# The decay rates of the gated delta rule, computed inside the stage of the heads instead of in a stage ahead of it

### Which function is being tuned?

```python
qkv = jax.nn.silu(_causal_conv(jnp.concatenate([gq, gk, gv], axis=-1), conv_w))
...
beta = jax.nn.sigmoid(gb.astype(F32_2))
log_decay = -jnp.exp(a_log.astype(F32_2)) * jax.nn.softplus(ga.astype(F32_2) + dt_bias.astype(F32_2))
o_g = _gated_delta_rule_chunked(q_g, k_g, v_g.reshape(b, s, GDN_HEADS, GDN_DV), log_decay, beta)
...
# in _gated_delta_rule_chunked
g_cum = jnp.cumsum(g, axis=-1)
decay = jnp.exp(jnp.where(causal, g_cum[..., :, None] - g_cum[..., None, :], -jnp.inf))
k_beta = k * bt[..., None]
q_g = q * jnp.exp(g_cum)[..., None]
k_g = k * jnp.exp(g_last[..., None] - g_cum)[..., None]
```

### What was edited?

The stage `gdn_decays` is gone. Its arithmetic stands at the head of the streams of `mixer_heads`, with the same instructions. On VectorE, the first part (`step_rates`) comes before the taps of head 0 and the second part (`keep_rates`) after the taps of block 1. On TensorE, the four small products (`cumulate`) come between blocks 1 and 2. On ScalarE, the activations come ahead of the first SiLU. The first weight slab is loaded in the second `settle`; the second slab and the tables in `mixer_heads`.

```diff
-def gdn_decays(nc, cst, lg, dt_bias, a_log, tok, w_ahead, first_slabs, tables):
...
+        with stage(nc, carried.all) as (s, block, _):
...
             @block.sync
             def _(sp):
+                for dst, src in zip((dt_bias, a_log), rows):
+                    sp.dma_start(dst[:, :], src.broadcast_to([P, HEADS])).then_inc(s.rates_in, 16)
                 sp.dma_start(par[:, :, :], taps.rearrange("h p b n -> p h (b n)")).then_inc(s.par_in, 16)
+                sp.dma_start(w[:, 1, :, :], slabs[1]).then_inc(s.ahead_in, 16)
+                for table, src in tables:
+                    sp.dma_start(table, src).then_inc(s.tables_in, 16)
                 sp.dma_start(dec[:, :], decay[0]).then_inc(s.dec_in, 16)
...
-                channel(0, 0, 4 * KC)
+                def cumulate():
+                    pe.wait_ge(s.rates_scaled, 1)
+                    for n, a in enumerate((0, 7)):
+                        g = tok[:, a, :, :].rearrange("p c h -> p (c h)")
+                        pe.matmul(ps[:, 0, 32 * n:32 * n + 16], cst("tri_f"), g, start=True, stop=True)
+                        mm = pe.matmul(ps[:, 0, 32 * n + 16:32 * n + 32], cst("ones"), g, start=True, stop=True)
+                    mm.then_inc(s.rates_summed, 1)
+
+                pe.wait_ge(carried.first, 16)
+                channel(0, 0, 2 * KC)
+                cumulate()
+                channel(0, 2 * KC, 4 * KC)
+                pe.wait_ge(s.decays, 1)
                 for h in range(HEADS):
...
+                act.activation(tok[:, 5, :, :], lg[:, :, HEADS:2 * HEADS], ACT.Sigmoid).then_inc(s.beta_ready, 1)
+                softplus_scalar(act, s, du, dv, 1)
+                act.wait_ge(s.rates_in, 32)
+                act.activation(a_log[:, :], a_log[:, :], ACT.Exp).then_inc(s.a_exp, 1)
+                act.wait_ge(s.decays, 1)
+                act.activation(tok[:, 2:5, :, :], tok[:, 2:5, :, :], ACT.Exp).then_inc(s.decays_exp, 1)
                 for b in range(4):
                     silu(0, b)
...
+                step_rates()
                 dve.wait_ge(s.par_in, 16)
                 for b in range(4):
                     for i in range(4):
                         tap(0, b, i)
+                    if b == 1:
+                        keep_rates()
+                dve.wait_ge(s.tables_in, 16 * len(tables))
+                dve.wait_ge(s.beta_ready, 1)
+                dve.wait_ge(s.decays_exp, 1)
+                link(dve.scalar_tensor_tensor(tok[:, 6, :, :], tok[:, 2, :, :], -1.0, tok[:, 5, :, :], ALU.mult, ALU.mult))
...
             settle(nc, cst, (None, None, scat, lambda b, h: ye[:, b, 512 * h:512 * h + 512]), (mod1[0:1, 5 * D:6 * D], a["norm2_post"]), (col_a, col_sh), x1, x2,
-                   (a["norm_mix"], part(mod2, 0, 1), part(mod2, 0, 0)), (a["ab_slab"], 2 * HEADS), wide(2 * HEADS), xT=xmT)
+                   (a["norm_mix"], part(mod2, 0, 1), part(mod2, 0, 0)), (a["ab_slab"], 2 * HEADS), wide(2 * HEADS), xT=xmT, ahead=[(w[:, 0, :, :], a["head_slabs"][0], heads_in.first)])
```

More of the change, by code:

```diff
@@ L2272, in mixer_heads @@
-def mixer_heads(nc, cst, xmT, tok, slabs, taps, decay, rope, norm_w, m, w, blank):
+def mixer_heads(nc, cst, xmT, lg, rows, tok, slabs, taps, decay, rope, norm_w, m, w, blank, tables, carried):
     LEVELS_UP = 7
@@ L2305, in mixer_heads @@
         nothing = sb("mh_nothing", [P, D])
+        dt_bias, a_log = sb("mh_dt_bias", [P, HEADS]), sb("mh_a_log", [P, HEADS])
+        dx, du, dv, dz = (sb(n, [P, CH2, HEADS])[:, :, :] for n in ("mh_dx", "mh_du", "mh_dv", "mh_dz"))
         ps = keep.enter_context(nc.psum_tensor("mh_ps", [P, 8, 512], F32))
-        with stage(nc) as (s, block, _):
+        with stage(nc, carried.all) as (s, block, _):
             both = lambda name: [s.named(f"{name}{k}") for k in range(2)]
@@ L2330, in _ @@
                 sp.wait_ge(s.blanked, 16 * (blank.shape[0] // P))
+                sp.wait_ge(s.tables_in, 16 * len(tables))
             @block.gpsimd
@@ L2353, in token @@
                     t, slot = n % 4, (1 + n // 4) % 2
+                    if h == 0 and n == 0:
+                        pe.wait_ge(s.ahead_in, 16)
                     if t == 0 and 4 * h + n // 4:
@@ L2718, in chain, with step_rates, keep_rates @@
                         dve.tensor_copy(og[:, 0, :], ps[:, 3, 0:DV]).then_inc(s.o_kept, 1)
+                def step_rates():
+                    dve.wait_ge(s.rates_in, 32)
+                    link(dve.tensor_tensor(dx, lg[:, :, 0:HEADS], per_unit(dt_bias[:, :], CH2), ALU.add))
+                    softplus_vector(dve, link, s, dx, du, dv, dz, 1)
+                    dve.wait_ge(s.a_exp, 1)
+                    link(dve.scalar_tensor_tensor(dx, dx, -1.0, per_unit(a_log[:, :], CH2), ALU.mult, ALU.mult))
+                    link(dve.tensor_scalar(du, dx, COARSE, None, ALU.add))
+                    link(dve.tensor_scalar(tok[:, 0, :, :], du, -COARSE, None, ALU.add))
+                    dve.tensor_tensor(tok[:, 7, :, :], dx, tok[:, 0, :, :], ALU.subtract).then_inc(s.rates_scaled, 1)
+                def keep_rates():
+                    dve.wait_ge(s.rates_summed, 1)
+                    cum, tot, cum_rest, tot_rest = (ps[:, 0, 16 * n:16 * n + 16].rearrange("p (c h) -> p c h", h=HEADS) for n in range(4))
+                    link(dve.tensor_copy(tok[:, 1, :, :], cum))
+                    link(dve.tensor_copy(tok[:, 8, :, :], cum_rest))
+                    link(dve.tensor_tensor(tok[:, 2, :, :], tok[:, 1, :, :], cum_rest, ALU.add))
+                    link(dve.tensor_copy(dx, tot))
+                    link(dve.tensor_tensor(tok[:, 3, :, :], dx, tot_rest, ALU.add))
+                    link(dve.tensor_tensor(dx, tot, tok[:, 1, :, :], ALU.subtract))
+                    link(dve.tensor_tensor(du, tot_rest, tok[:, 8, :, :], ALU.subtract))
+                    link(dve.tensor_tensor(tok[:, 4, :, :], dx, du, ALU.add))
+                    dve.sem_inc(s.decays, 1)
+                step_rates()
                 dve.wait_ge(s.par_in, 16)
@@ L3308, in program @@
         late = keep.enter_context(ExitStack())
+        heads_in = Sems(nc, keep)
         with ExitStack() as mixer:
@@ L3344, in program @@
             xmT = keep.enter_context(nc.sbuf_tensor("xmT", [P, KC, SEQ], F32, side="right"))
+            w = late.enter_context(nc.sbuf_tensor("mh_w_ahead", [P, 2, KC, 512], F32, side="right"))
             settle(nc, cst, (None, None, scat, lambda b, h: ye[:, b, 512 * h:512 * h + 512]), (mod1[0:1, 5 * D:6 * D], a["norm2_post"]), (col_a, col_sh), x1, x2,
-                   (a["norm_mix"], part(mod2, 0, 1), part(mod2, 0, 0)), (a["ab_slab"], 2 * HEADS), wide(2 * HEADS), xT=xmT)
+                   (a["norm_mix"], part(mod2, 0, 1), part(mod2, 0, 0)), (a["ab_slab"], 2 * HEADS), wide(2 * HEADS), xT=xmT, ahead=[(w[:, 0, :, :], a["head_slabs"][0], heads_in.first)])
         xe_dram = scratch("xe_dram", (NE * SLOTS + 2 * SEQ, D))
@@ L3358, in program @@
                 masks = lambda name: levels[:, LEVEL_WHERE[name][0]:LEVEL_WHERE[name][1]] if name in LEVEL_WHERE else cst(name)
[L3359 to L3363, removed]
+                mixer_heads(nc, masks, xmT, wide(2 * HEADS), (a["gdn_dt_bias"], a["gdn_a_log"]), tok, a["head_slabs"], a["gdn_taps"], a["ret_decay"],
+                            rope, norm_w[:, :], m, w, xe_dram[0:NE * SLOTS, :],
+                            ((rope[:, :, :, :], a["rope"]), (levels[:, :], a["levels"]), (norm_w[:, :], a["gdn_norm"].broadcast_to([P, DV])),
+                             (route_b, a["route_b"].broadcast_to([P, 20]))), heads_in)
+            late.close()
             gate_of = lambda lo, hi, n: mod2[0:1, 5 * D + lo:5 * D + hi].broadcast_to([n, hi - lo])
```

### Where does the old version spend its time?

How to read it: one execution, slowest core, us unless ns; L and a number is a source line. 1 busy time by engine, 2 the same in 40 slices (tenths; PEclk the granted TensorE clock), 3 DMA queues, 4 the chain that set the end, 5 groups by cost and what they waited for, 6 DMA issues and landing times. The chain is left out here.

```text
span 3533.0 us, 54424 instructions
## 1 busy us (share of the span) xinstructions
PE 3070.6 (87%) x23420; PEld 1647.0 (47%) x23420; DVE 1409.4 (40%) x2936; ACT 999.0 (28%) x1928; POOL 219.5 (6%) x169
## 2 busy tenths in 40 slices
PE   7789998886799999699995877887989899985996
PEld 3455665555655555444442322334455555542432
DVE  3566676676447657600023110103332424333122
ACT  2344444453125565500021000002324242410001
POOL 0222221221000000000000000000000000000001
PEclk9899999998799999799997999998999999996998
DMA  4122222222122221243057999974211121027997
GB/s 178 53 71 79 73 85 69 84 83 66 68 73 68 85 90 42 102 151 119 0 215 321 421 421 421 421 281 161 75 48 51 48 75 48 0 94 290 427 427 309
DMA packets 118063, 546.90 MB, mean 155 GB/s; under 512 B 32209, under 2 KB 35009, under 8 KB 82497
## 3 DMA queue, kind: packets, MB, share of 16 engines
q1 hardware_dynamic: 111776, 524.69, 38.4%
q0 software_dynamic: 3456, 12.58, 1.0%
q10 hardware_dynamic: 2592, 6.16, 0.4%
HBM read 511.74 MB, written 31.65 MB: 154 GB/s over the span
## 5 line engine op out<-in xcount | busy, mean ns | idle before, releaser
L2364 PE MATMUL mh_ps<-mh_w_ahead,xmT 128*128 128x512 f32 x768 | 336.5, 593 | 0.0
L2099 PE MATMUL ex_ps<-ex_ring,ex_xs 128*64 128x512 f32 x896 | 242.8, 630 | 54.5 <-DMA ex_ring<-expert_slabs_in 44.8
L536 PE MATMUL rw_ps<-hT,rw_w 128*128 128x512 f32 (+1 forms) x640 | 264.7, 540 | 9.9 <-PEq L63 5.8
L2364 PEld LDWEIGHTS mh_ps<-mh_w_ahead,xmT 128*128 128x128 f32 x768 | 144.7, 190 | 167.2 <-issue 165.2
L2099 PEld LDWEIGHTS ex_ps<-ex_ring,ex_xs 128*64 128x64 f32 x896 | 81.5, 145 | 205.8 <-issue 203.4
L1315 PE MATMUL sg_ps<-hTp,sg_w 128*128 128x512 f32 x384 | 171.6, 600 | 0.0
L536 PEld LDWEIGHTS rw_ps<-hT,rw_w 128*128 128x128 f32 x640 | 112.4, 194 | 88.7 <-issue 78.2
L2348 PE MATMUL mh_ps<-xmT,mh_w_ahead 128*128 128x512 f32 x256 | 125.1, 623 | 14.8 <-PEq L63 8.6
L2183 DVE TENSOR_TENSOR ex_hid<-ex_hid,ex_ps 128x512 f32<-128x512 f32 x16 | 11.0, 688 | 287.5 <-PE ex_ps L2099 287.5
L3007 PE MATMUL ge_ps<-ge_ring,ge_xs 128*64 128x512 f32 x512 | 116.0, 606 | 2.8 <-DVE ge_xs L3111 2.8
L1841 PE MATMUL se_ps<-se_w,se_mT 128*128 128x512 f32 x256 | 113.6, 601 | 5.1 <-DMA se_w<-w_out_in 5.1
(11 more groups left out here) (619 smaller groups left out, 5288.3 us busy)
## 6 DMA issues: line engine op xcount, KB each, us to landing
ex_ring<-expert_slabs_in SPq DMA_DIRECT2D x148, 1024.0 KB, 27.0
ge_ring<-expert_slabs_in SPq DMA_DIRECT2D x50, 2048.0 KB, 15.6
mh_w_ahead<-head_slabs_in SPq DMA_DIRECT2D x16, 2048.0 KB, 7.8
rw_mod_w<-mod_w_in SPq DMA_DIRECT2D x64, 384.0 KB, 4.1
ex_first<-expert_slabs_in SPq DMA_DIRECT2D x22, 1024.0 KB, 26.2
rw_mod_w<-ada_in SPq DMA_DIRECT2D x64, 256.0 KB, 3.1
sg_kern<-cum_dram SPq DMA_DIRECT2D x64, 256.0 KB, 3.3
ex_ring<-expert_slabs_in SPq DMA_DIRECT2D x7, 2048.0 KB, 14.0
```

The lines of the kernel that those rows point to most:

```text
L536: mm = pe.matmul(where[j, part], w[:, k, P * j:P * j + P], tokens, start=k == 0, stop=k == KC - 1)
L2099: mm = pe.matmul(ps[halves[j], bank, :], src[:, k, halves[j]], home(g + j)[0][:, k, :], start=k == 0, stop=k == KC - 1)
L2364: mm = pe.matmul(ps[:, 4 + t, :], xmT[:, k, P * t:P * t + P], w[:, slot, k, :], start=k == 0, stop=k == KC - 1)
```

### How fast was the old version?

| what | before |
|---|---|
| time, median of 3 runs (lowest to highest) | 3535.07 us (3532.3 to 3535.83) |
| span of the profiled execution | 3533.0 us |
| TensorE busy | 3070.6 us (87%) |
| VectorE busy | 1409.4 us (40%) |
| ScalarE busy | 999.0 us (28%) |
| largest group: token-major products of the heads, TensorE | 336.5 us, 768 records of 593 ns |
| channel-major products of the heads, TensorE | 125.1 us, 256 records of 623 ns |

### What was predicted before the run?

The prediction took the order of the stages, not arithmetic or bandwidth, to bound the kernel where the change acts. 18.6 us saved less 1 to 2 us for the small products took 3535.07 to 3518 us, range 3512 to 3525.

### What happened to the run time?

The edit saved 0.6% of the run time.

The changed kernel takes 3514.31 us (median of 4 runs, 3509.99 to 3516.22); the kernel before took 3535.45 us in the same comparison. The ratio is 0.994, with a 95% interval of 0.9928 to 0.9952: 21.1 us less, and 17.0 to 25.5 us by the interval. The spans of the two profiled executions are 3512.0 and 3533.0 us. The busy time of TensorE hardly moves (3070.6 us before, 3072.0 us after); what is gone is its idle time.

What follows compares the result with a forecast made beforehand.

Steps and rivals of the forecast that it cites:

- 18.6 us come off, because the first product can start where the stage of the rates began.: Seam between residual stage and heads: the first product moves from 2454.42 to 2435.78 us, taking 18.6 us off.
- The four small products add 1 to 2 us.: TensorE's stream in the heads: the small products took 1.96 us, perhaps half at full clock; 1 to 2 us added.
- The chain of the rates hides behind the first two blocks of products (blocks 0 and 1), with 8 us to spare.: Start of the heads: two blocks end near 2451.9 us, scaled rates are ready at 2443.9, 8 us earlier.
- If the small gap at the seam keeps the clock up, the slow start of block 0 is saved too, 2.4 us.: Block 0 of the heads: with the clock kept up, 6.79 us in place of 9.24, a possible extra 2.4 us saved.
- If the earlier slab slows the residual stage's own loads, one to three us are lost.: Residual stage: loading the first slab there might slow the stage's own loads, losing one to three us.
- The way to a slower time, a clock that stays at half through blocks 1 to 3 and the first token-major block, 27 us more.: Start of the heads: half clock adds four times 6.79, 27.2 us, giving 3545 us; chance of a slower kernel 0.04.
- The sum, 17 us and 3518 us.: Whole kernel: 18.6 less 1 to 2 us is about 17 us, taking 3535.07 to 3518 us.

### Why was the prediction right, and where it was off?

The main cause: the stage that made the delta rule's rates held TensorE for 19.6 us between the end of the residual stage (its last instruction is the copy of the logits) and the first product of the heads, with no work but four small products in it; after the change TensorE starts 1.0 us after that copy. The stretch from the copy to the first token-major product of head 0, called the seam here, took 49.17 us before and 30.92 us after. Two causes of the old wait lay one over the other. The loads, 5.5 MB in one queue, landed last, at 18.6 us after the copy; the chain of small instructions that makes the rates ended at 13.2 us. With the loads alone moved to other stages, the chain was uncovered: the first product came 13.6 us after the copy, the seam was 6.4 us shorter, and the kernel took 3528.27 us in place of 3535.96. With the chain alone moved into the stage of the heads, and the first slab loaded only there, that slab was uncovered: the first product came at 10.5 us, the seam was 7.3 us shorter, and the kernel took 3527.18 us. The two gains make 13.6 us, while both together shortened the seam by 18.3 us in one pair of traces and 16.8 in the other. The prediction did not ask which of the two had ended the old stage; its sum did not need it, as the change takes both away.

On the loads, the Trainium skill, "DMA: Bandwidth & Descriptors", section "Anatomy of one DMA — SWDGE (gpsimd) path", gives for one DMA on the GpSimd path about 2.0 us and the bytes at 436 GB/s. By it 5.5 MB, taken as one transfer, are an estimated 14.6 us; here, as two slabs and four tables on the DMA queue of SyncE, the trace has 16.8 us from the first slab's issue to the last landing, and the measurement decides.

Point by point:

- *18.6 us come off, because the first product can start where the stage of the rates began.* The first product moved from 19.61 to 1.01 us after the copy, 18.60 us, and by 18.49 us in a second pair of traces. Right.
- *The four small products add 1 to 2 us.* They stand between blocks 1 and 2 at a granted clock of 1.00, and the step from one block's taps to the next is 7.76 us in place of 6.86: 0.90 us. This term was sized a little too large; at 0.50, in the old stage, they had taken 1.90 us.
- *The chain of the rates hides behind the first two blocks of products (blocks 0 and 1), with 8 us to spare.* The scaled rates were ready 7.7 us before TensorE came to its small products, and it has no wait in the stretch but the 1.2 us at the boundary. The changed kernel with the small products put ahead of block 0 shows what this is worth: TensorE waits 9.5 us for the rates, the seam is 9 to 11 us longer and the time 3527.03 us.
- *If the small gap at the seam keeps the clock up, the slow start of block 0 is saved too, 2.4 us.* It did not come true, as the gap was not what had taken the clock down: the granted clock was already 0.50 (1.2 GHz) in the 4.14 us up to the first product, most of them the residual stage's last products with TensorE busy for 2.90 us. It rose to 1.00 (2.4 GHz) about 3 us after the first product in one trace and about 6 us after it in another (0.50 for the first 3.36 us and a mean of 0.81 over the next 6.83), so block 0 took 8.69 and 10.19 us, where the kernel before took 9.24 and 9.35. So the change made block 0 0.55 us shorter in one pair and 0.84 us longer in the other, and the sum had no term for this. The Trainium skill, "TensorE: Matmul & The Clock Gate", section "Part 1: The HAM clock gate", says that the slow state is the default and that activity releases it; the trace agrees, with 0.50 up to the seam and 1.00 a few microseconds into steady products.
- *If the earlier slab slows the residual stage's own loads, one to three us are lost.* Nothing was lost: from the stage's first product to the start of the copy it took 75.1 us before (2359.5 to 2434.62) and 75.1 us after (2357.8 to 2432.94).
- *The way to a slower time, a clock that stays at half through blocks 1 to 3 and the first token-major block, 27 us more.* It did not happen; the granted clock is 1.00 from the first tap of block 0 to the end of that token-major block, and the step from the taps of block 0 to those of block 1 is 6.79 us before and after.
- *The sum, 17 us and 3518 us.* The seam gave 16.8 to 18.3 us, which is the size that was summed; that it came this near is in part luck, since the length of block 0, which was not in the sum, moved it by 0.55 us one way and 0.84 us the other. The medians differ by 21.1 us, 3514.31 against 3535.45. In the first pair of traces the 2.8 us beyond the seam are 1.7 us that were there before the copy, in stages that the change doesn't touch (the merge's first products already stand at 1503.5 and 1505.4 us), 1.6 us of head 0, where a fall of the clock that the other traces have is missing, and -0.5 us behind head 0. In a second pair, profiled later, the changed kernel's copy came 2.4 us later than that of the kernel before, three heads took 480.4 and 480.5 us, and the spans differ by 14.2 us. That the 2.8 us were work of the change is not shown; the interval of the measured gain begins at 17.0 us, so a gain of the seam's size is within it. Whether a microsecond or two of the medians' difference belongs to the change, by the moment at which later stages start, stays open.

### What carries over to other kernels?

Before a short stage is moved or folded, list all that its end waits for, each with its own landing or ending time; taking one away is worth only the distance to the next, here 6.4 us for the loads and 7.3 us for the chain, and together 17 to 18. A chain of small instructions cost nothing here once the busy engine had independent work ahead of the point where it needs the result. The point is placed by the time at which that result is ready, here 7.7 us before it is wanted. When a gain of half a per cent is to be understood, measure the stretch in which the change acts, since outside it two traces of one and the same kernel differed by 1.1 us and by 3.0 us at the copy of the logits alone.

### What did the runs show of the hardware?

- A stage boundary (the drain of all five streams, the barrier, the start of the next five) costs little: 0.83 us on TensorE for an extra, empty stage, 0.86 us from the last instruction of one stage to the first product of the next. The old stage was dear for what it made TensorE wait for, 19.6 us.
- The first block of the heads (8 products of 128x512) took between 8.69 and 10.25 us in eight traces, with the same instructions, by when the granted clock rose from 0.50 to 1.00 after the first product: about 3 us after it in the trace of 8.69 us, and not before 4.86 us after it in that of 10.25 us. With the clock up, the next block took 6.79 us.
- Three heads with the same instructions took between 478.9 and 483.4 us in these traces. In the two traces of the changed kernel the difference is 1.5 us, and lies in head 0: in one and the same stretch of 10 us the granted clock was 1.00 in the one (head 0 in 158.06 us) and 0.83 in the other (159.68 us). Two of the other kernels had 0.66 there and 0.83 in a second stretch, with head 0 in 162.55 and 162.71 us.
